# A one-hot stationary operand in one run of 128 per token, instead of interleaved by four tokens

### What is the reference?

```python
def peer(h, wq, k1, k2, u, v):
    ...
    e1 = jnp.take_along_axis(i1, flat // PEER_TOPK, axis=-1)   # 0..127, first key half
    e2 = jnp.take_along_axis(i2, flat % PEER_TOPK, axis=-1)    # 0..127, second key half
    experts = e1 * N_KEYS + e2
    gates = jax.nn.softmax(best, axis=-1).astype(h.dtype)
    ...
    def one_block(args):
        xb, eb, gb = args
        a = jnp.einsum("td,thkd->thk", xb, u[eb])
        act = gb * jax.nn.gelu(a)
        return jnp.einsum("thk,thkd->td", act, v[eb])
```

### What was edited?

`hot2` held groups of four tokens, with the 128 keys of one token four elements apart; now the 128 keys of a token lie one behind the other. The write compares `iota_c`, the numbers 0 to 127 in bfloat16, repeated over the 8 tokens, with each token's key repeated 128 times along the innermost dimension. The matmuls read `hot2` with a step of one. `hot1[j]` and its writes stay as they were, and one small copy ahead of the loop makes `iota_c`.

```diff
-        hot2 = at("hot2", 176, [P, 2, 2, P, 4], BF16)
+        hot2 = at("hot2", 176, [P, 2, 8, P], BF16)
...
+        iota_c = at("iota_c", 211.5, [P, P], BF16)
...
+            T_.mark(dve.tensor_copy(iota_c[:], iota_f[:]))
             T_.mark(dve.tensor_copy(iota4[:], iota_f[:].unsqueeze(2).broadcast_to([P, P, 4])))
...
                     one = T_.mark(dve.tensor_tensor(hot1[2][:, u], iotas, of_tokens(e1_c, tok), ALU.is_equal))
-                    dve.tensor_tensor(hot2[:, u], iotas, of_tokens(e2_c, tok), ALU.is_equal)
+                    dve.tensor_tensor(hot2[:, u], iota_c[:].unsqueeze(1).broadcast_to([P, 8, P]),
+                                      e2_c[:, tok].unsqueeze(2).broadcast_to([P, 8, P]), ALU.is_equal)
...
-                                last = pe.matmul(o, hot2[:, u, g, :, q], hot1[j][:, u, g, :, q], start=(j == 0), stop=(j == 2))
+                                last = pe.matmul(o, hot2[:, u, 4 * g + q, :], hot1[j][:, u, g, :, q], start=(j == 0), stop=(j == 2))
```

### What does the profiler show before the change?

The page is one execution under the profiler, slowest core; times in us unless marked ns, Lnnn a source line. Parts: engine busy times, 40 slices in busy tenths (PEclk is TensorE's granted clock), DMA queues, the critical chain, the costliest instruction groups (busy, mean ns, idle before and its releaser), DMA issues.

```text
span 3620.1 us, 46724 instructions
## 1 busy us (share of the span) xinstructions
PE 3302.0 (91%) x17301; PEld 3012.7 (83%) x17301; DVE 2658.1 (73%) x3062; ACT 1100.8 (30%) x1015; POOL 847.9 (23%) x456
## 2 busy tenths in 40 slices
PE   1598877879979899999989999999999998999999
PEld 0386655547758799999989999999999998999999
DVE  6858996875473389888877777775777777677777
ACT  2122113433122244444333322222333332333332
POOL 0205671000020002222101222220343333333333
PEclk7699889989979999999999999999999999999999
DMA  8572111214524447777657777776999999999997
GB/s 353 212 295 74 70 64 55 96 71 189 197 102 160 154 145 268 269 286 268 232 195 266 278 282 284 288 273 253 352 349 343 349 345 330 343 342 350 343 349 290
DMA packets 241084, 883.47 MB, mean 244 GB/s; under 512 B 17680, under 2 KB 132496, under 8 KB 169744
## 3 DMA queue, kind: packets, MB, share of 16 engines
q1 hardware_dynamic: 161552, 545.82, 40.9%
q0 software_dynamic: 55296, 268.46, 19.9%
q10 hardware_dynamic: 24192, 68.64, 5.1%
HBM read 824.13 MB, written 58.72 MB: 244 GB/s over the span
## 4 chain that ended last, share of the span: by engine, by line
PE 60%; DVE 17%; issue 13%; DMA 6%; ACT 4%; DVEq 1%; SPq 0%; POOL 0%; ACTq 0%; PEldq 0%; POOLq 0%
PE bank L1608 9%; PE bank L1610 9%; PE bank L1609 9%; PE bank L1307 8%; PE bank L1309 7%; PE bank L1308 7%; DVE u_row L1138 3%; ACT w_hi L448 3%; DMA w_raw<-wwq 2%; PE bank L1583 2%; DMA ada_w<-wada 2%; PE bank L1499 2%; PE bank L1500 2%; PE bank L1501 2%; DVE hot L1216 1%
## 5 line engine op out<-in xcount | busy, mean ns | idle before, releaser
L779 DVE TENSOR_TENSOR w_lo<-w_raw,w_hi 128x2048 fp32r<-128x2048 f32 (+1 forms) x309 | 701.4, 2270 | 774.2 <-ACT w_hi L448 763.4
L1307 PE MATMUL bank<-act_hi,w_hi 128*128 128x384 f32 (+1 forms) x2840 | 1033.6, 364 | 201.7 <-POOL act_lo L406 106.0
L448 ACT ACTIVATE w_hi<-w_raw 128x2048 fp32r<-128x2048 f32 (+1 forms) x327 | 621.9, 1902 | 1559.5 <-PE bank L1309 835.8
L1308 PE MATMUL bank<-act_lo,w_hi 128*128 128x384 f32 (+1 forms) x2840 | 1016.7, 358 | 0.0
L1309 PE MATMUL bank<-act_hi,w_lo 128*128 128x384 f32 (+1 forms) x2840 | 1015.7, 358 | 0.0
L1307 PEld LDWEIGHTS bank<-act_hi,w_hi 128*128 128x128 f32 x2840 | 549.0, 193 | 272.0 <-issue 164.9
L1608 PE MATMUL bank<-wt_hi,w_hi 128*128 128x384 f32 x2048 | 688.9, 336 | 17.5 <-DVEq L1268 9.0
L1609 PE MATMUL bank<-wt_lo,w_hi 128*128 128x384 f32 x2048 | 686.8, 335 | 0.0
L1610 PE MATMUL bank<-wt_hi,w_lo 128*128 128x384 f32 x2048 | 686.6, 335 | 0.0
L1309 PEld LDWEIGHTS bank<-act_hi,w_lo 128*128 128x128 f32 x2840 | 548.3, 193 | 35.7
L1308 PEld LDWEIGHTS bank<-act_lo,w_hi 128*128 128x128 f32 x2840 | 549.8, 194 | 30.6 <-issue 0.2
(11 more groups left out here) (235 smaller groups left out, 2853.3 us busy)
## 6 DMA issues: line engine op xcount, KB each, us to landing
w_raw<-u SPq DMA_DIRECT2D x128, 1024.0 KB, 7.8
w_raw<-v SPq DMA_DIRECT2D x128, 1024.0 KB, 5.1
ada_w<-wada SPq DMA_DIRECT2D x80, 1024.0 KB, 5.1
gelu_l<-gelu_scratch SPq DMA_DIRECT2D x64, 768.0 KB, 6.4
gate_l<-gate_scratch SPq DMA_DIRECT2D x64, 768.0 KB, 9.4
w_raw<-win SPq DMA_DIRECT2D x27, 1024.0 KB, 6.8
gelu_scratch<-gelu_s ACTq DMA_DIRECT2D x128, 192.0 KB, 2.5
gate_scratch<-g_chunk ACTq DMA_DIRECT2D x8, 3072.0 KB, 12.4
```

The lines of the kernel that those rows point to most:

```text
L448: act.activation(w_hi[n0 % 2][:, 0:width], w_raw[n0 % 2][:, 0:width], ACT.Copy).then_inc(hi_done, 1)
L779: dve.tensor_tensor(w_lo[s][:, 0:width], w_raw[s][:, 0:width], w_hi[s][:, 0:width].bitcast(F32), ALU.subtract).then_inc(lo_done, 1)
L1307: pe.matmul(out, wh, hi_t(k), start=(k == 0), stop=False)
L1308: pe.matmul(out, wh, lo_t(k), start=False, stop=False)
```

### How long did it take before?

| | before |
|---|---|
| time, median of 3 runs | 3619.91 us (3618.64 to 3622.04) |
| the profiled execution: its time, its span | 3621.95 us, 3620.1 us |
| PE busy | 3302.0 us (91%) |
| DVE busy | 2658.1 us (73%) |
| ACT busy | 1100.8 us (30%) |
| POOL busy | 847.9 us (23%) |
| stretch with the one-hot work, 1903 to 2456 us: PE, DVE busy | 537.12, 404.62 of 553.00 us |
| the same stretch: granted clock of TensorE, DMA share | 0.99, 0.75 |

### Faster or slower?

Run time stayed within half a per cent, up by 0.20%.

The kernel takes 3628.74 us (median of 16 runs) against 3620.78 us before (16 runs), a ratio of 1.0020 with an interval of 1.0013 to 1.0028: 8 us slower. One run of after took 10131.23 us, at a listed clock of 1.0, and is left out of the ratio.

The account below looks back on a forecast made before the run. The prediction took VectorE's one-hot leg, then one batch of 24 matmuls paced by its weight loads, as the bound of each turn. 24 x (0.46 - 1.2) = -18 us, with 6 us taken back for the clock, gave 3608 us, range 3590 to 3636.

Parts of the forecast that it names:

- The path: One-hot turns, 1903 to 2456 us: VectorE's leg, then TensorE's first 24 matmuls and dense job; second batch of 24 off it.
- The weight load: One-hot matmuls: the strided stationary load, 117 ns, sets their pace; a contiguous one takes 75 ns, saving 1.2 us a turn.
- The floor of 58 ns for 128 columns: Bound on a faster load's gain: dense matmuls of 384 columns start every 0.17 us, so 128 columns would need 58 ns.
- The slower write: Second half's one-hot write on VectorE, with a repeated token operand: about 1.15 us instead of 685 ns, 0.46 us more a turn.
- The clock: TensorE waits about 2.4 us a turn instead of 0.7, so its granted clock falls; 6 us taken back from the gain.
- The strongest way to slower: One-hot turns: load stays at 117 ns, write costs 11 us, clock 5 us more, 3636 us; slower given 0.30.
- the sum: Over the 24 turns: 24 x (0.46 - 1.2) = -18 us, less 6 us for the clock, giving 3608 us.

### Why the prediction missed

**The main cause.** The kernel became 8 us slower (3620.78 to 3628.74 us) because VectorE's write of the one-hot stationary operand went from 685 to 1217 ns, and once a turn (23 times in all) TensorE waits for it: 28.4 us of waiting instead of 15.9, +12.5 us. The faster weight load that was to pay for it did not come: the batches of 24 matmuls went from 3.00 to 2.94 us, 48 x 0.06 = 2.9 us. For 1.9 us fewer dense matmuls ran at half clock (24 instead of 37). That makes +7.7 us, against +8.0 measured over the stretch. With the slow write put alone on the old layout the kernel took 3630.04 us against 3622.64, with nearly the same wait (27.6 us). This shows that the slow write is enough for the loss. It does not show that the new layout would be as fast as the old without it: with a fast write there, the kernel still took 3629.19 us, as the clock fell more often (below).

**The path: right.** The prediction put on the path, once a turn, VectorE's leg of split, dot products and one-hot writes, then one batch of small matmuls and a dense job; the second batch it put off the path. The trace of after shows the wait ahead of the first batch at 1.24 us instead of 0.70, and ahead of the other none. The growth, 0.54 us, is the growth of the write, 0.53. Where both batches became shorter by 1.47 us at full clock (the moving operand read as one run, on the old layout), the wait grew from 0.70 to 2.12 us: what the second batch saved became waiting, as the prediction had it.

**The weight load: the step that failed.** The prediction took the recorded 117 ns of a weight load for what sets the pace of the small matmuls, and estimated that a load from one run would bring them from 125 to 75 ns, 1.2 us a turn. Measured: a saving of 0.06 us a turn on the path. The 125 ns were a reading too high to begin with, a batch of 2.99 us divided by 24; without the last matmul's 0.30 us the starts were 117 ns apart, and after the change 115. That this is the very length of a load's record made the load look like the limit, but it was the other operand. With the stationary operand still interleaved and only the moving one read as a run of 128, the starts stood 57 ns apart (24 matmuls in 1.53 us, the last 0.22), and the time was 3602.27 us against 3622.64. In that run a load is still recorded at 119 ns in the mean while 24 of them take 1.38 us. So the records of successive loads overlap, and that one is as long as the distance said nothing on which operand bound. The rows of before could not tell the load from the moving operand, as each matmul has both. The floor of 58 ns for 128 columns came from the dense matmuls, whose moving operand has a step of one; here it had a step of four, which the prediction overlooked. The Trainium skill (Advanced Engine Details and Errata, SBUF Cachelines) asks for at least two hits on a 16-byte line to absorb the access latency. A step of four bfloat16, 8 bytes, makes two hits a line; by that rule the moving operand would be read at full speed, and the measurement, 115 to 117 ns against 56 to 57, says otherwise.

**The slower write: right in kind, a little small.** Forecast was 1.15 us, 0.46 more; measured are 1.217 us and 0.53 more, 24 x 0.07 = 1.7 us over the estimate. The new token operand is repeated along the innermost dimension. The trace bears out the rule of the Trainium skill (VectorE: DVE Perf Modes, What auto-detection actually checks) that the two-element mode wants a step of one: with a run of keys in place of the repeated operand the write was back at 685 ns, in the same layout.

**The clock: wrong sign, and no simple price.** The prediction took 6 us off its gain because TensorE would stand idle longer and its clock would fall. The kernel after the change waits longer, but its clock fell four times in the stretch, as before. Fewer dense matmuls met the half clock, 24 against 37, since these falls began inside a batch of small matmuls, which took 2.94 us at a granted clock of 0.76 as at 1.00. That is where the 1.9 us come from; the prediction had no such term. The old layout with the slow write waits nearly as long and has two falls, 12 dense matmuls at half clock. The other way round, the new layout with the fast write has a wait of 16.7 us, like before, but ten falls, 94 such matmuls, and took 3629.19 us. So undoing the slow write there did not bring the time back: the wait was gone, and the clock took as much. Two runs that lengthened the wait by 0.2 us a turn, by cutting the gate writes in two, gave 68 (new layout) and 54 (old). What decides in which turns the clock falls is not settled; that it is the sum of the idle time alone is ruled out, and a part of the layout is possible.

**The strongest way to slower** was named: the load stays, the write costs its part. That is what happened, at 3628.74 instead of the 3636 us given for it; the 5 us added for the clock did not come. It was held for the less likely case, because the load was thought to bind. That the measured time lies within the stated range of 3590 to 3636 us is owed to this case, and not to the sum.

### What carries over to other kernels?

Where small matmuls stand as far apart as their recorded load lasts, that doesn't say that the load binds: change the step of one operand at a time and look at the distance from start to start; here the moving operand's step doubled it, and the stationary one's was worth 2%. A batch's length divided by its matmuls is not that distance, as the last matmul's end is in it. A change of layout for TensorE is paid by whoever writes it: look whether an operand of that write becomes a repeated one, and whether that write is the last thing TensorE waits for. Differences of 0.2% in a stretch in which TensorE waits in every turn can also come from the clock alone, so count the matmuls at half clock on both sides before a time is put down to a wait. The rest of the program varies too: outside of this stretch the profiled executions of the eight kernels took from 3061.5 to 3069.9 us.

### What was not expected of the hardware?

- The moving operand with a step of four bfloat16 elements makes 128-column matmuls start 115 to 117 ns apart, against 56 to 57 ns from one run; the stationary operand with the same step costs 1 to 2 ns.
- Such a batch of 24 with the step of four took 2.94 us at a granted clock of 1.00 and of 0.76; with both operands in a run the clock counts, 1.51 us at 1.00 and 2.74 at 0.50.
- Loads recorded at 113 ns in the median stood 55 ns apart (24 in 1.38 us, the last 0.11).
- With both operands in a run, the batch right behind a wait of 2.64 us ran at half clock in 20 of 24 turns. The batch off the path became faster, TensorE waited 60.6 us in all instead of 28.4, and the kernel was only 4 us faster than the change as made.
- The falls of the clock did not follow the waiting time: 37, 94, 54, 68, 12 and 24 slow dense matmuls at 15.9, 16.7, 20.5, 21.5, 27.6 and 28.4 us of wait.
